# x brought in by row slices, two key chunks joined, bias transposes and state stores moved

### What is the reference?

```python
proj = x @ w_in                      # FoX q/k/v/f | GLA q/k/v/r/low rank | branch gates
logf = log_sigmoid(fa + b_fgate)     # A: forgetting attention, 8 heads x 64
oa = fox_mixer(qa, ka, va, logf, fox_past)
la = log_sigmoid(a1 @ w_a2 + b_a2) / 16
ob, S_fin = gla_mixer(qb * dk ** -0.5, kb, vb, la, gla_S0)   # B: 4 heads, dk 128, dv 256
ob = rms(ob) * g_gla * silu(rb)
merged = sigmoid(ga) * (oa @ w_a_out) + sigmoid(gb) * (ob @ w_b_out)
x1 = LN(alpha * x + merged @ w_o)
up = x1 @ w_up                       # 1024 -> 5632, causal conv of width 3, val * gelu(gate)
x2 = LN(alpha * x1 + ffn @ w_down)
y = LN(alpha * x2 + (p @ w_pl) * sigmoid(x2 @ w_plg))
# returned too: ka, va, logf, S_fin, the conv state; for a prompt of 1024 frames
# and for 8 samples of 16 frames with a cache of 256
```

### Which lines change?

Six parts of x become eight slices, one for each row group with all columns. The weights of the first two key chunks are loaded between the first slices, and those of the third ahead of the parameters. `first_two` computes both chunks slice by slice (`kb` 0 and `kb` 1), with the small logits behind slices 3 and 7. The forget sum comes behind `kb` 2, the low-rank decay steps are spread over the `k` chunks, and the bias transposes go from beside `kb` 2 to beside `k` 1. In the list of the attention's steps (FOX_AT: scores, maxima, shift and sums, values) most slots are one later, so the last pair ends two later. The stores of the two states go out behind up-projection steps 8 and 13, and the load of `p` goes from the last w_o chunk to step 18. Some tiles lie elsewhere in memory for this.

```diff
@@ -51,7 +51,6 @@
 QF = HALO + OWN
 XC = NP + W
 FA = 32
-X_PARTS = [(slice(4 * half, 4 * half + 4), g) for half in range(2) for g in range(3)]
 LOW = (32, 64, 96)
 THIRDS = ((0, 348), (348, 696), (696, XC))
 XB = W + 1
@@ -185,7 +184,9 @@
                   ("qbO", H_B * W), ("kbO", H_B * W), ("zO", H_B * W), ("bias", TILES * H_A), ("biasS", KS), ("lfO", W),
                   ("mx", 2 * QF), ("mt", 8), ("dg", 2 * QF), ("sums", 2 * QF), ("dl", 3 * H_B), ("vb", KT * W))
 
-        place(off["v"], ("fz", XC), ("ft", XC), ("ff", XC), ("brow", TILES * P + KS), ("clf", PAST), ("low", XC), ("wa2", H_B * DK))
+        place(off["v"], ("fz", XC), ("ft", XC), ("ff", XC), ("brow", TILES * P + KS), ("clf", PAST))
+        place(off["vO"], ("wa2", H_B * DK))
+        place(off["vb"], ("low", XC))
 
         e2 = place(e, ("xp_hi", KT * XC), ("xp_lo", KT * XC))
         place(e, ("kt_hi", NPT * 512), ("kt_lo", NPT * 512), ("sc", 3 * KT * QF), ("b", H_B * W), ("X", 2 * H_B * W),
@@ -197,7 +198,9 @@
         place(off["rms"], ("pS", 3 * P))
 
         e3 = place(e2, ("zp", H_B * NP), ("kbp", H_B * NP), ("tmp", 2 * NP))
-        place(e2, ("x_raw", KT * XC), ("wfa", KT * FA))
+        place(off["kp"], ("x_raw0", 3 * XC))
+        place(e2, ("x_raw1", 3 * XC))
+        place(off["tmp"] - 456, ("x_raw2", 2 * XC), ("wfa", KT * FA))
         place(e2, ("gt", KT * 512))
         e4 = place(e2, ("h", NC_FF * W), ("U", 2 * 2 * WU), ("yc", 2 * 2 * W))
         place(e2, ("vM", 2 * 512), ("vSH", 2 * 512), ("ksM", 512), ("ksS", 512), ("ksH", 512))
@@ -226,7 +229,9 @@
             off[f"ring_hi{i}"] = off["ring_hi"] + i * D
         ring_h, ring_l = [rounded(f"ring_hi{i}", D) for i in range(HI_SLOTS)], [rounded(f"ring_lo{i}", D) for i in range(SLOTS)]
         xo = at("xo", KT, W)
-        xph, xpl, xpr = rounded("xp_hi", KT, XC), rounded("xp_lo", KT, XC), raw("x_raw", KT, XC)
+        xph, xpl = rounded("xp_hi", KT, XC), rounded("xp_lo", KT, XC)
+        x_rows = [raw("x_raw0", 3, XC), raw("x_raw1", 3, XC), raw("x_raw2", 2, XC)]
+        xpr = [x_rows[k // 3][:, k % 3, :] for k in range(KT)]
         wfat = raw("wfa", KT, FA)
         kp, v = at("kp", 4, NP), at("v", 9, 512)
         kO, vO, qO, oO = (at(n, 4, W) for n in ("kO", "vO", "qO", "oO"))
@@ -291,7 +296,7 @@
         s_par, s_fin, s_sin = sem("params_in"), sem("fox_small_in"), sem("sample_cache_in")
         s_w = [sem(f"weights_in{i}") for i in range(SLOTS)]
         s_wh, s_wl = sem("weights_hi_ready"), sem("weights_lo_ready")
-        s_xi = [sem(f"x_past_in{i}") for i in range(len(X_PARTS))]
+        s_xi = [sem(f"x_past_in{i}") for i in range(KT)]
         s_wfa, s_xoi, s_xh, s_xl = sem("forget_weights_in"), sem("x_own_in"), sem("x_hi_ready"), sem("x_lo_ready")
         s_act, s_dve, s_pool = sem("act_step"), sem("dve_step"), sem("pool_step")
         s_low, s_wa2 = sem("low_rank_hi_ready"), sem("low_rank_weights_ready")
@@ -323,34 +328,28 @@
         def step(name, *args):
             PLAN.append((name, *args))
 
-        step("xin", 0)
-        step("split", 0)
-        for i in range(1, len(X_PARTS)):
-            step("xin", i)
-        step("fa")
-        step("split", 1)
-        for h in range(H_B):
-            chunk("both", NKB + h, "kb", h)
-            if h == 0:
-                step("fsum")
-                step("forget")
-                continue
-            if h == 1:
-                step("la", 0)
-            step("la", h)
-            if h == 2:
-                step("biasT")
-            if h >= 1:
-                step("dec1", h - 1)
-            if h >= 2:
-                step("dec2", h - 2)
+        for k in range(KT):
+            step("xin", k)
+            if k < 2:
+                step("split", k)
+        step("split", 2)
+        step("first")
+        step("split", 3)
+        chunk("both", NKB + 2, "kb", 2)
+        step("fsum")
+        step("forget")
+        chunk("both", NKB + 3, "kb", 3)
+        step("la", 0)
         for j in range(4):
             chunk("both", NK + j, "k", j)
-            if j == 0:
-                step("dec1", 3)
-                step("dec2", 2)
+            if j < 3:
+                step("la", j + 1)
             if j == 1:
-                step("dec2", 3)
+                step("biasT")
+            step("dec1", j)
+            if j:
+                step("dec2", j - 1)
+        step("dec2", 3)
         for j in range(4):
             chunk("both", NV + j, "v", j)
             if j:
@@ -368,7 +367,7 @@
         def extra_at(slot, *what):
             extra.setdefault(slot, []).append(what)
 
-        FOX_AT = [(0, 3, 4, 6), (6, 8, 9, 11), (11, 13, 14, 16), (16, 18, 19, 21)]
+        FOX_AT = [(0, 4, 5, 7), (7, 9, 10, 12), (12, 14, 15, 17), (17, 19, 20, 23)]
         for slot in range(44):
             for d, names in ((3, ("FP",)), (2, ("FB", "FX")), (1, ("FM",)), (0, ("FS",))):
                 for pair in range(4):
@@ -545,33 +544,43 @@
                     ins = mm(out, w[:, k0 + k, :], x[:, k, :], start=(k == 0), stop=(k == nk - 1))
                 return ins
 
-            def small_logits(o, i):
-
-                kk, g = X_PARTS[i]
+            def small_logits(o, g, half):
+
                 c0, c1 = THIRDS[g]
-                pe.wait_ge(s_wfa, 16)
-                pe.wait_ge(s_xi[i], 16)
-                for k in range(kk.start, kk.stop):
+                for k in range(4 * half, 4 * half + 4):
                     r = k % 4 * FA
-                    ins = mm(o[g][r:r + FA, 0:c1 - c0], wfat[:, k, :], xpr[:, k, c0:c1], start=(k < 4), stop=(k >= 4))
-                if i >= 3:
+                    ins = mm(o[r:r + FA, 0:c1 - c0], wfat[:, k, :], xpr[k][:, c0:c1], start=(half == 0), stop=(half == 1))
+                if half == 1:
                     ins.then_inc(filled("fa", g), 1)
 
-            def first_both():
-
-                o = [take(pe, "kb", 0, g) for g in range(3)]
-                of = [take(pe, "fa", g) for g in range(3)]
-                small_logits(of, 0)
-                w, l = split_weights(NKB)
-                for i, (kk, g) in enumerate(X_PARTS):
-                    c0, c1 = THIRDS[g]
-                    if i + 1 < len(X_PARTS):
-                        small_logits(of, i + 1)
-                    pe.wait_ge(s_xl, i + 1)
-                    for k in range(kk.start, kk.stop):
-                        ins = split_mm(o[g][:, 0:c1 - c0], w[:, k, :], l[:, k, :], xph[:, k, c0:c1], xpl[:, k, c0:c1], k == 0, k == KT - 1)
-                    if i >= 3:
-                        done(NKB, ins, "kb", 0, g)
+            def first_keys(o, h, k):
+
+                pe.wait_ge(s_xl, k + 1)
+                w, l = split_weights(NKB + h)
+                for g, (c0, c1) in enumerate(THIRDS):
+                    ins = split_mm(o[g][:, 0:c1 - c0], w[:, k, :], l[:, k, :], xph[:, k, c0:c1], xpl[:, k, c0:c1], k == 0, k == KT - 1)
+                    if k == KT - 1:
+                        done(NKB + h, ins, "kb", h, g)
+
+            def first_two():
+
+                o = [[take(pe, "kb", h, g) for g in range(3)] for h in range(2)]
+                of = [take(pe, "fa", g) for g in range(2)]
+                for h in range(2):
+                    for k in range(2):
+                        first_keys(o[h], h, k)
+                for k in range(2, KT):
+                    for h in range(2):
+                        first_keys(o[h], h, k)
+                    if k == 3:
+                        pe.wait_ge(s_wfa, 16)
+                        for g in range(2):
+                            small_logits(of[g], g, 0)
+                for g in range(2):
+                    small_logits(of[g], g, 1)
+                of.append(take(pe, "fa", 2))
+                for half in range(2):
+                    small_logits(of[2], 2, half)
 
             def forget_sum():
 
@@ -915,8 +924,8 @@
                 done(n, own_chunk(n, o[:, 0:XB], g2, ready=norm_ready(1) if j == 0 else None), "pg", j)
 
             for s, *a in PLAN:
-                if s == "both" and a[0] == NKB:
-                    first_both()
+                if s == "first":
+                    first_two()
                 elif s == "both":
                     both(*a)
                 elif s == "own":
@@ -1025,7 +1034,7 @@
                 if kind == "v" and j >= 2:
                     product(act, "VT", j - 2, 2)
                 if (kind, j) == ("k", 0):
-                    read(act, "bias")
+                    act.wait_ge(s_row, 1)
                 row = past[:, j % 2] if kind == "v" else past[:, j]
                 for g, (c0, c1) in enumerate(THIRDS):
                     o = product(act, kind, j, g)
@@ -1145,13 +1154,14 @@
                 if s == "split":
                     split(*a)
                 elif s == "xin":
-                    act.wait_ge(s_xi[a[0]], 16)
-                    kk, g = X_PARTS[a[0]]
-                    c = slice(*THIRDS[g])
-                    copy(xph[:, kk, c], xpr[:, kk, c]).then_inc(s_xh, 1)
```

(40 more changed lines are left out.)

### What did one profiled run look like?

One profiled execution on the slowest core, in us unless ns is written; L12 is line 12 of the kernel. 1 busy time (PEld: TensorE's weight loads), 2 busy tenths in 40 slices (PEclk: granted clock), 3 DMA queues, 4 the chain that ended last, 5 costly groups with the idle time before them and its releaser, 6 DMA issues.

```text
span 581.0 us, 10067 instructions; the slowest of 8 cores (574.3 to 581.0 us)
## 1 busy us (share of the span) xinstructions
PE 552.9 (95%) x4113; PEld 528.4 (91%) x4113; DVE 246.8 (42%) x605; ACT 195.8 (34%) x392; POOL 48.2 (8%) x140
## 2 busy tenths in 40 slices
PE   1989999999999899999999999999998999999994
PEld 0789999999999788899899999999998999999993
DVE  1544554100004855454653412521685666600356
ACT  3458878112326553433232432200600000000255
POOL 0000000000000102000000000002033333300001
PEclk9989999999999999999999999999999999999998
DMA  7941111111115422263544443788589787788851
GB/s 205 314 159 37 38 37 63 47 37 36 51 60 173 117 75 81 101 224 109 182 151 140 143 149 110 249 260 262 178 246 305 261 263 262 263 264 261 269 158 41
DMA packets 28028, 92.64 MB, mean 159 GB/s; under 512 B 2872, under 2 KB 6856, under 8 KB 27856
## 3 DMA queue, kind: packets, MB, share of 16 engines
q1 hardware_dynamic: 27984, 92.01, 49.2%
HBM read 89.66 MB, written 2.34 MB: 158 GB/s over the span
## 4 chain that ended last, share of the span: by engine, by line
PE 86%; DMA 4%; DVE 4%; SPq 3%; ACT 2%; issue 1%; ACTq 0%; DVEq 0%
PE ps L545 36%; PE ps L532 10%; PE ps L534 10%; PE ps L533 10%; PE ps L895 8%; DMA sb<-wts 4%; PE ps L658 2%; SPq L1800 2%; PE ps L695 1%; PE ps L738 1%; PE ps L672 1%; DVE sb L1254 1%; PE ps L779 1%; PE ps L797 1%; PE ps L621 1%
## 5 line engine op out<-in xcount | busy, mean ns | idle before, releaser
L545 PE MATMUL ps<-sb 128*128 128x146 f32 (+1 forms) x1824 | 237.9, 289 | 2.0 <-DMA sb<-wts 2.0
L545 PEld LDWEIGHTS ps<-sb 128*128 128x128 f32 x1824 | 232.0, 190 | 3.7 <-DMA sb<-wts 2.3
L1006 ACT ACTIVATE sb<-ps 128x146 f32<-128x146 f32 (+5 forms) x135 | 48.0, 385 | 159.8 <-PE ps L534 90.6
L532 PE MATMUL ps<-xp_hi_r,ring_hi_r 128*128 128x348 f32 (+1 forms) x288 | 95.1, 330 | 0.3 <-ACT sb L1044 0.3
L533 PE MATMUL ps<-xp_lo_r,ring_hi_r 128*128 128x348 f32 (+1 forms) x288 | 94.1, 327 | 0.0
L534 PE MATMUL ps<-xp_hi_r,ring_lo_r 128*128 128x348 f32 (+1 forms) x288 | 94.0, 326 | 0.0
L1254 DVE SCALAR_TENSOR_TENSOR sb<-sb 128x146 f32<-128x146 f32 (+2 forms) x178 | 59.8, 389 | 33.5 <-ACT sb L1012 30.5
L532 PEld LDWEIGHTS ps<-xp_hi_r,ring_hi_r 128*128 128x128 f32 x288 | 55.4, 192 | 5.2 <-issue 4.7
L533 PEld LDWEIGHTS ps<-xp_lo_r,ring_hi_r 128*128 128x128 f32 x288 | 55.5, 193 | 0.0
L534 PEld LDWEIGHTS ps<-xp_hi_r,ring_lo_r 128*128 128x128 f32 x288 | 55.4, 192 | 0.0
L895 PE MATMUL ps<-sb 128*128 128x146 f32 x352 | 44.0, 287 | 0.0
(11 more groups left out here) (180 smaller groups left out, 543.4 us busy)
## 6 DMA issues: line engine op xcount, KB each, us to landing
sb<-wts SPq DMA_DIRECT2D x148, 512.0 KB, 4.5
sb<-xnat SPq DMA_DIRECT2D x8, 448.0 KB, 3.8
x_raw_raw<-xall SPq DMA_DIRECT2D x4, 696.0 KB, 12.3
sb<-params SPq DMA_DIRECT2D x1, 1597.5 KB, 17.4
x_raw_raw<-xall SPq DMA_DIRECT2D x2, 692.0 KB, 13.6
sb<-xown SPq DMA_DIRECT2D x1, 584.0 KB, 19.9
o_y<-sb SPq DMA_DIRECT2D x4, 146.0 KB
sb<-ck SPq DMA_DIRECT2D x1, 512.0 KB, 5.6
```

What stands on the lines that cost most here:

```text
L532: mm(out, w, x, start=first, stop=False)
L545: ins = mm(out, w[:, k0 + k, :], x[:, k, :], start=(k == 0), stop=(k == nk - 1))
L1006: return act.activation(out, in_, ACT.Copy, scale=scale)
```

### What were the times without the change?

| | |
|---|---|
| median of the timed runs | 585.0 us (584.97 to 586.33) |
| profiled execution, its own time | 582.83 us |
| its span, slowest core (core 2) | 581.0 us |
| spans of the other cores | 574.3 to 580.3 us |
| TensorE busy | 552.9 us (95%) |
| VectorE, ScalarE, GpSimd busy | 246.8, 195.8, 48.2 us |
| from HBM, mean over the span | 89.66 MB, 158 GB/s |
| last product of the first key chunk ends, core 2 | 32.4 us |
| ScalarE busy from 60 to 80 us | 16.3 us |

### What did the forecast say?

TensorE, busy for 95% of the span, was taken as the bound. Gains of 4.8, 2.0 and 2.0 us sum to 8.8 us; 8 were taken, as the slowest core may change: 577 us, range 573 to 581 us.

### Did it help?

Faster: a run takes 1.1% less time than it did.

The changed kernel takes 578.1 us where the kernel before takes 585.0 us: 6.9 us less, a ratio of 0.989 with a 95% interval of 0.985 to 0.993. The profiled execution has a span of 576.2 us on its slowest core, core 5, and 572.3 to 576.2 us over the eight; before it was 574.3 to 581.0 us. The cores lie closer together: that is part of the gain, since the slowest one is timed.

What follows compares the result with a forecast made beforehand.

Steps and rivals of the forecast that it cites:

- 4.8 us at the start: Start of the kernel: earlier first product 3.0 us, no idling or slow matmuls 1.7 us each, less 1.6 us for logits.
- The first split product: Start: a 0.53 MB slice replaces a 0.71 MB part, so TensorE begins at about 12 instead of 15.0 us, 3.0 us.
- The late weights: Second key chunk's weights, behind the parameters until 33.9 us: 1.7 us of idling and 1.7 us of slow matmuls would go.
- The attention term: Attention: waits for the maxima (0.9 us) and the sums (1.1 us) get one slot more and should go, 2.0 us.
- The store term: Up-projection: state stores go out one at a time, the weights' lead rebuilt between; 2.0 us on this core, less on others.
- The rival that it named: Each of four decay rounds overruns its key chunk by 5 us on ScalarE; kernel ends at 589 us; chance of slower 0.03.

### Why was the prediction right in its size, with one of its three terms of the wrong sign and part of another misread?

The prediction was 577 us, with 573 to 581 us as the range; 578.1 us was measured, 6.9 us less than before. It summed three gains: 4.8 us at the start, 2.0 us in the attention, 2.0 us from the stores.

**The main cause is the new start.** With the old start and the old places of the decay and bias steps, but the new attention slots and stores, the kernel took 586.1 us, no less than the kernel before (ratio 0.9995, 0.997 to 1.002); with the new start, 578.1 us. By the mean of the eight cores' spans the start, with the decay and bias steps that move with it, is worth 6.2 us (580.3 to 574.1 us, in separate timings). No run separates those steps from it; all that TensorE waited for them before was one wait of 0.3 us. The first product with the core's own columns, behind all the key and value chunks, begins at 163.8 us on average instead of 168.1 us in the kernel before, and on the latest core at 164.8 us instead of 171.2 us. So the gain forecast, 4.8 us, lies between the 4.3 us found there and the 6.2 us of the spans.

The steps inside that term came out differently. The first split product was expected at 12 us because a slice is smaller than a part was; it began at 8.6 to 11.9 us, 10.1 us on average, against 14.4 us. On every core it waited last not for the slice but for the low half of the first weights, VectorE's part of the split, so the smaller slice is not what it waited for in the end. TensorE's very first matmul comes 1.7 us later than before (10.1 instead of 8.4 us), since the small logits no longer run ahead. From there to the first own product its idle time fell from 4.7 to 0.5 us on average. Of the 4.7 us, 3.3 us lay ahead of the second group of logits and 1.1 us inside the forget sum.

**The late weights were misread, and their share is not shown.** The prediction laid 3.4 us on the second chunk's weights, said to land behind the parameters at 33.9 us. The transfer that landed then was that of the third chunk's weights; the second chunk's had landed at 32.6 us. What waited was the last piece of the forget sum, which stands between the two chunks: it needed a PSUM bank that ScalarE empties only after rounding the third chunk's weights. The wait was 1.7 us on the slowest core, as forecast, but 1.1 us on average, and the half-clock stretch behind it came on two cores of eight. With the second chunk's weights loaded ahead of the parameters and nothing else changed, the kernel took 586.5 us against 586.1 us: the third chunk's weights then landed 2.6 us later than before, and the forget sum still waited. In the changed kernel the third chunk's weights land at 25.3 us at the latest, the forget sum begins at 52.3 us instead of 31.1 us on average, two chunks later, and neither wait is left. Moving the third chunk's weights alone was not tried, so it is open how much of the gain that would give.

When the new start gave all slices to the first chunk before the second, the kernel took 580.1 us, and the mean span grew by 1.6 us. Joining the chunks is about a quarter of the start's 6.2 us; the rest lies in slices, order of loads and postponed sums together, and how it divides among them was not measured.

**The attention term had the wrong sign.** The prediction took two waits of 0.9 and 1.1 us and gave each one slot more. Both did go. But the list of slots is also the order of VectorE's queue and of TensorE's. With the old list put back, the changed kernel took 575.5 us, 2.6 us less; the ratios to the kernel before, 0.981 (0.976 to 0.986) and 0.989 (0.985 to 0.993), are from separate timings, and their intervals just touch. The mean span fell by 3.0 us, and no single execution of one kernel overlaps one of the other. Of this, 0.7 us was there before the attention steps began, which leaves 2.3 us for the moved slots. With slots and stores alone changed on the kernel before, on one chip, the mean span grew by 0.7 us although the stores give 2.0 us, which puts the slots at 2.7 us. They cost what they were counted to save, or more. The rows show three parts of it:

- Ahead of the first product with the turned keys, TensorE waits for VectorE's split in both kernels. Before, the transposes of the first two maxima lay in that gap and left idle pieces of 0.9 and 0.8 us. Moved one slot on, they leave a single piece of 2.3 us, and the transposes are still to be done.
- The last pair's sums now come one slot later on VectorE, in front of the scaling of the first decay level, and TensorE waits 1.8 us there. It did not before. Together the idle pieces are 4.1 us with the new list and 2.8 us with the old one.
- TensorE's clock falls to half more often. With the new list, 20 of 32 traced cores had a stretch at half clock that began between 186 and 199 us, where the 2.3 us of idling lies; with the old list 4 of 24 had one. Right behind the wait of 1.8 us, 7 of 32 had one, and none of 24 with the old list. Near 310 us, behind 24 matmuls of 32 columns that both lists have, it was 30 of 32 against 12 of 24. A stretch near 190 us costs about 1.6 us: eight matmuls at 0.43 us for 0.23 us.

With the first pair's maxima alone put back, the single piece split again and half clock near 190 us was on 2 cores of 8, near 310 us on 4 of 8. The mean span fell by 1.5 us, while the timed median stayed at 578.0 us. That the 2.3 us of idling brings the slow stretch there is thus borne out by the traces, not by the time. Why the slow stretches near 310 us follow the list as well stays open.

**The store term was right.** The wait for weights in the up-projection, 2.0 us on the slowest core and 1.9 us on average over the eight, fell to 0.2 us on average (1.2 and 0.5 us are left on two cores). With both stores put back behind step 4 it returned (1.8 us on average, 2.6 us on the slowest core), the mean span grew by 2.0 us, and the kernel took 581.9 us.

The terms as measured by the mean span are -6.2, -2.0 and +3.0 us, which add up to -5.2 us: the spans fell from 579.3 us (the middle of the two chips on which the kernel before has many executions) to 574.1 us. The rest of the 6.9 us is that the cores lie closer together. The spans come from separate timings, and the stages give less than they do for two of the terms, 4.3 us for the start and 2.3 us for the slots. The one profiled execution of the kernel before had a mean span of 577.3 us, lower than the 579.3 us taken here. The prediction's -4.8, -2.0 and -2.0 us gave -8.8 us, of which it took 8. That its total came near 6.9 us is luck in part: a start that gave about what was forecast, or more, met an attention term of the wrong sign. The rival that it named, four decay rounds that overrun on ScalarE by 5 us each, did not show: no wait on ScalarE's part is left among TensorE's waits. Its price does not add up either: four overruns of 5 us less the gain of 8 us are 12 us above the kernel before, which is 597 us, while the 589 us named are 12 us above the forecast of 577 us.

### What carries over to other kernels?

A slot list that all engines walk sets the queue of each of them. A row "TensorE waits for VectorE" says that VectorE is late, not that TensorE's step should come later; look at what the moved step leaves behind in both queues, and whether small steps were filling an idle piece. A late transfer in the chain should be identified by its time of issue, and the path from its landing to TensorE followed through every engine's order: here it was the third chunk's weights, which stopped ScalarE, which kept a PSUM bank, and moving the second chunk's load gave nothing. Moving everything that needs late data behind two more chunks left no wait at all. With a metric of the slowest core, read the mean of the spans and the lengths of stages too: they told differences of 1.5 us apart where the median could not.

### What did the runs show of the hardware that was not expected?

- A single idle piece of 2.3 us ahead of a dense run of matmuls was followed by a stretch at 1.2 GHz on 20 of 32 cores. With the same gap in pieces of 0.9 and 0.8 us and two small transposes between, it was 4 of 24 cores, and 2 of 8 where the first pair's slot alone was put back. The matmuls of 512 columns took 0.43 us in the slow stretch and 0.23 us outside it, from start to start.
- At the start all eight cores read at once, and core 5 moved 327 GB/s from 15 to 33 us with its DMA engines 98% busy. The Trainium skill, "HBM Reference", section "Specifications (TRN2)", gives about 358 GB/s as the share of a core when both cores of a domain stream; the trace agrees over the 18 us, while single microseconds of them reach 403 GB/s.
